# gMLP's output bias taken into the bf16 rows of the value bias, in an eight-core two-layer trunk

**Profile.** One profiled execution on the slowest core, in us unless ns is written; L12 is line 12 of the kernel. 1 busy time (PEld: TensorE's weight loads), 2 busy tenths in 40 slices (PEclk: granted clock), 3 DMA queues, 4 the chain that ended last, 5 costly groups with the idle time before them and its releaser, 6 DMA issues. The chain is left out here.

```text
span 858.1 us, 8505 instructions; the slowest of 8 cores (837.4 to 858.1 us)
## 1 busy us (share of the span) xinstructions
PE 565.6 (66%) x2922; PEld 230.2 (27%) x2931; DVE 492.0 (57%) x1109; ACT 223.7 (26%) x471; POOL 418.8 (49%) x442
## 2 busy tenths in 40 slices
PE   7999999966665443444333478878784556455665
PEld 2557985533321010100000024322452101001111
DVE  5757879477576776869684520020358556464441
ACT  4745875222102201120121042130331202012010
POOL 6239100056556665556665745454017765535553
PEclk9998899988777555555555589989996655565558
DMA  9999979989999999999999999989989999999996
GB/s 265 329 341 331 310 220 331 338 268 325 327 320 323 334 325 321 331 325 328 326 328 321 326 324 321 310 266 321 302 300 302 327 324 327 318 334 319 319 323 240
DMA packets 64814, 269.62 MB, mean 314 GB/s; under 512 B 7720, under 2 KB 8104, under 8 KB 58500
## 3 DMA queue, kind: packets, MB, share of 16 engines
q0 software_dynamic: 55392, 201.39, 72.3%
q1 hardware_dynamic: 9152, 67.50, 23.9%
q10 hardware_dynamic: 228, 0.19, 0.1%
HBM read 268.79 MB, written 0.26 MB: 314 GB/s over the span
## 5 line engine op out<-in xcount | busy, mean ns | idle before, releaser
L494 POOL DMA_INDIRECT arena<-in_u_table,arena x192 | 182.8, 952 | 283.2 <-DVE arena L1015 131.1
L1544 PE MATMUL acc<-raw,arena 128*64 128x512 f32 x424 | 164.2, 868 | 124.0 <-DMA raw<-in_v_table,arena 118.3
L1091 DVE SCALAR_TENSOR_TENSOR arena<-arena,mid 128x1024 f32<-128x1024 f32 x128 | 156.0, 1218 | 119.0 <-DMA arena<-in_u_table,arena 114.5
L1544 PE MATMUL acc<-arena 128*64 128x512 f32 x344 | 131.2, 854 | 105.5 <-DMA arena<-in_v_table,arena 105.3
L506 POOL DMA_INDIRECT raw<-in_v_table,arena x106 | 100.4, 947 | 62.0 <-issue 26.4
L731 ACT ACTIVATE arena<-arena 128x4 f32<-128x4 f32 x48 | 9.9, 205 | 393.3 <-DVE arena L1091 393.3
L506 POOL DMA_INDIRECT arena<-in_v_table,arena x86 | 82.6, 960 | 45.3 <-issue 19.0
L803 DVE TENSOR_TENSOR wsp<-raw,wsp 128x2048 bf16<-128x2048 f32 x36 | 85.8, 2413 | 23.6 <-ACT wsp L540 23.3
L1544 PEld LDWEIGHTS acc<-raw,arena 128*64 128x64 f32 x424 | 31.9, 176 | 248.6 <-issue 190.9
L1544 PEld LDWEIGHTS acc<-arena 128*64 128x64 f32 x344 | 26.1, 173 | 196.8 <-issue 184.8
L1091 DVE SCALAR_TENSOR_TENSOR arena<-arena,pair 128x1024 f32<-128x1024 f32 x48 | 58.5, 1219 | 31.6 <-DMA arena<-in_u_table,arena 31.2
(11 more groups left out here) (308 smaller groups left out, 633.0 us busy)
## 6 DMA issues: line engine op xcount, KB each, us to landing
raw<-in_stream SPq DMA_DIRECT2D x38, 1024.0 KB, 10.3
raw<-in_stream SPq DMA_DIRECT2D x6, 2048.0 KB, 19.8
wsp<-in_stream SPq DMA_DIRECT2D x5, 2048.0 KB, 16.9
arena<-in_u_table,arena POOLq DMA_INDIRECT x192, 17.3
raw<-in_stream SPq DMA_DIRECT2D x4, 512.0 KB, 10.7
raw<-in_v_table,arena POOLq DMA_INDIRECT x106, 16.9
arena<-in_v_table,arena POOLq DMA_INDIRECT x86, 16.0
xres<-in_x_main SPq DMA_DIRECT2D x1, 512.0 KB, 4.5
```

Source lines behind the costliest of these rows:

```text
L494: pool.indirect_dma_start(u_rows[g % U_RING], None, u_tables[layer], bass.IndirectOffsetOnAxis(ap=expert[:, r, k:k + 1], axis=0)) \
L1091: nc.vector.scalar_tensor_tensor(u_rows[g % U_RING], u_rows[g % U_RING], 1.0, x_, ALU.mult, ALU.mult, accum_out=dots[:, r, k:k + 1]).then_ ...
L1544: mm = nc.tensor.matmul(acc_[OWN * half:OWN * half + OWN, :], diag[v % DIAGS], v_row(layer, v)[:, 512 * half:512 * half + 512], start=laye ...
```

**Timings so far.**

| what | before |
|---|---|
| time, median of 3 | 853.71 us (853.37 to 857.6) |
| the profiled execution's own time | 859.92 us |
| its span (slowest core, core 6) | 858.1 us |
| spans of the 8 cores | 837.4 to 858.1 us |
| TensorE busy, matmul | 565.6 us, 66% |
| VectorE / ScalarE / GpSimd busy | 57% / 26% / 49% |
| TensorE busy from 20 to 30 us | 8.22 of 10 us |
| TensorE busy from 40 to 60 us | 19.65 of 20 us |
| TensorE busy from 80 to 120 us | 40.00 of 40 us |
| TensorE busy from 200 to 400 us | 101.36 of 200 us |
| DMA engines, mean share from 200 to 400 us | 1.00, 325 GB/s |

**Reference program.**

```python
def chunk_gmlp(h, w_in, b_in, ln_g, ln_b, w_s, b_s, w_out, b_out):
    z = jax.nn.gelu(h @ w_in + b_in)               # 1024 -> 6144
    u, v = z[..., :GMLP_HALF], z[..., GMLP_HALF:]
    v = layernorm(v, ln_g, ln_b)
    ...
    v = jnp.einsum('gij,bnjgc->bnigc', w, v) + b_s.T[None, None, :, :, None]
    y = u * v.reshape(B, S, GMLP_HALF)
    return y @ w_out + b_out                       # 3072 -> 1024, added to x
```

**Patch.** The output bias becomes two more rows (of 512) beside the six of the value bias, so GpSimd's pieces stand on 24 partitions and the picking matrix has eight columns of 128. The output bias is then two bf16 products of 24x128 by 24x512, placed at the end of chunk 0; the main bias product of chunk 0 goes behind the edge products. Loads: b_s is first on ScalarE's queue, then the value bias and output bias three times each (the value bias was on GpSimd's queue), and the columns (gains and biases by partition) last.

```diff
+NB = NV + 2
@@ gpsimd, bias_pieces
-                pool.wait_ge(sem("vbias_loaded"), 16 * 3)
+                pool.wait_ge(sem("vbias_loaded"), 16 * 6)
...
-                nc.gpsimd.tensor_copy(bias_pick, pick.unsqueeze(2).broadcast_to([3 * NV, NV, P])) \
+                nc.gpsimd.tensor_copy(bias_pick, pick.unsqueeze(2).broadcast_to([3 * NB, NB, P])) \
...
-            for r in range(3):
-                pool.dma_start(bias_rest[NV * r:NV * (r + 1), :], v_bias.rearrange("(c n) -> c n", c=NV)) \
-                    .then_inc(sem("vbias_loaded"), 16)
@@ scalar
+            act.dma_start(spread_row[:, :], b_s).then_inc(sem("bs_loaded"), 16)
+            for r in range(3):
+                act.dma_start(bias_rest[NB * r:NB * r + NV, :], v_bias.rearrange("(c n) -> c n", c=NV)) \
+                    .then_inc(sem("vbias_loaded"), 16)
+                act.dma_start(bias_rest[NB * r + NV:NB * (r + 1), :], rows[0].rearrange("(c n) -> c n", c=2)) \
+                    .then_inc(sem("vbias_loaded"), 16)
             act.dma_start(cols[:, :], columns).then_inc(sem("cols_loaded"), 16)
-            act.dma_start(spread_row[:, :], b_s).then_inc(sem("bs_loaded"), 16)
-            act.dma_start(bias_row[:, :], rows[0:1, :]).then_inc(sem("rows_loaded"), 16)
@@ tensor, v_chunk
-                        if c == 0 and i == 0 and k == 4:
-                            out_bias()
...
-                if c == 0:
-                    pe.wait_ge(sem("bias_split"), 7)
-                    pe.wait_ge(sem("chunk_at"), 3)
-                mm = nc.tensor.matmul(bank, bias_pick[:, c, :], bias_rows, start=False, stop=True)
-                mm.then_inc(sem("v_mm"), 1)
+                def main_bias():
+                    nc.tensor.matmul(bank, bias_pick[:, c, :], bias_rows, start=False, stop=True).then_inc(sem("v_mm"), 1)
                 if c == 0:
                     pe.wait_ge(sem("hT_lo"), 3)
+                else:
+                    main_bias()
...
+                if c == 0:
+                    pe.wait_ge(sem("bias_split"), 7)
+                    pe.wait_ge(sem("chunk_at"), 3)
+                    main_bias()
...
+                if c == 0:
+                    out_bias()
@@ tensor, out_bias
-                pe.wait_ge(sem("rows_loaded"), 16)
                 for half in range(2):
-                    nc.tensor.matmul(accs[half], ones[0:1, :], bias_row[0:1, 512 * half:512 * half + 512],
+                    nc.tensor.matmul(accs[half], bias_pick[:, NV + half, :], bias_rows,
                                      start=True, stop=True).then_inc(sem("out_bias"), 1)
```

More of the change, by code:

```diff
@@ L90, in build @@
         wide = sb("wide", [P, D])
-        bias_row = wide[0:1, :]
         gain_b = sb("gain_b", [P, D])
@@ L97, in build @@
         row_at = sb("row_at", [P, 2])
-        chunk_at = sb("chunk_at", [P, NV])
+        chunk_at = sb("chunk_at", [P, NB])
         iota16 = sb("iota16", [P, TOPK])
@@ L148, in build @@
         heTf = vm[:, D:D + 512].rearrange("p (k t) -> p k t", k=KT)
[L151 to L154, removed]
+        bias_rest = mix_add_flat[0:3 * NB, 0:512]
+        bias_part = vm[0:3 * NB, HALF // 2:HALF // 2 + 256].bitcast(BF16)
+        bias_rows = arena[0:3 * NB, y_at:y_at + 256].bitcast(BF16)
+        bias_pick = arena[0:3 * NB, y_at + 256:y_at + 256 + NB * P // 2].bitcast(BF16).rearrange("p (c t) -> p c t", c=NB)
         a = Area()
@@ L404, in bias_pieces @@
                     nc.gpsimd.affine_select(out=row_at[:, n:n + 1], in_=row_at[:, n:n + 1], pattern=[[0, 1]],
-                                            compare_op=ALU.is_ge, fill=0.0, base=-NV * (n + 1),
+                                            compare_op=ALU.is_ge, fill=0.0, base=-NB * (n + 1),
                                             channel_multiplier=1).then_inc(sem("pool_chain"), 1)
                 pool.wait_ge(sem("pool_chain"), 5)
-                pool.wait_ge(sem("vbias_loaded"), 16 * 3)
+                pool.wait_ge(sem("vbias_loaded"), 16 * 6)
                 for m in range(2):
@@ L411, in bias_pieces @@
                     pool.wait_ge(sem("bias_split"), 3 * m + 1)
-                    nc.gpsimd.tensor_scalar(bias_part, bias_part, row_at[0:3 * NV, m:m + 1], None, ALU.mult) \
+                    nc.gpsimd.tensor_scalar(bias_part, bias_part, row_at[0:3 * NB, m:m + 1], None, ALU.mult) \
                         .then_inc(sem("bias_split"), 1)
@@ L417, in bias_pieces @@
                 nc.gpsimd.tensor_copy(bias_rows, bias_rest).then_inc(sem("bias_split"), 1)
-                pick = chunk_at[0:3 * NV, :]
-                nc.gpsimd.tensor_tensor(pick, ident[0:3 * NV, 0:NV], ident[0:3 * NV, NV:2 * NV], ALU.add) \
+                pick = chunk_at[0:3 * NB, :]
+                nc.gpsimd.tensor_tensor(pick, ident[0:3 * NB, 0:NB], ident[0:3 * NB, NB:2 * NB], ALU.add) \
                     .then_inc(sem("chunk_at"), 1)
                 pool.wait_ge(sem("chunk_at"), 1)
-                nc.gpsimd.tensor_tensor(pick, pick, ident[0:3 * NV, 2 * NV:3 * NV], ALU.add).then_inc(sem("chunk_at"), 1)
+                nc.gpsimd.tensor_tensor(pick, pick, ident[0:3 * NB, 2 * NB:3 * NB], ALU.add).then_inc(sem("chunk_at"), 1)
                 pool.wait_ge(sem("chunk_at"), 2)
-                nc.gpsimd.tensor_copy(bias_pick, pick.unsqueeze(2).broadcast_to([3 * NV, NV, P])) \
+                nc.gpsimd.tensor_copy(bias_pick, pick.unsqueeze(2).broadcast_to([3 * NB, NB, P])) \
                     .then_inc(sem("chunk_at"), 1)
@@ L1563, in own_attention @@
                 if v == 64:
-                    pe.wait_ge(sem("rows_loaded"), 16 * 3)
+                    pe.wait_ge(sem("rows_loaded"), 16 * 2)
                     pe.wait_ge(sem("dot_done0"), TOPK * (OWN_TURNS[-1] + 1))
```

**Outcome.** Run time stayed within half a per cent, down by 0.39%.

The changed kernel took 850.86 us, the median of 16 runs (the kernel before, run beside it, 853.16 us). The ratio is 0.9961, with a 95% interval of 0.9944 to 0.9978: faster by 0.39%, or 3.3 us (1.9 to 4.8). Two of the 16 runs after, 870.08 and 873.95 us, fell in a slower state of the chip and stay out of the ratio. The two medians lie 2.3 us apart, the means of the other runs 3.4 (854.0 and 850.6 us).

A forecast was written before the change was run, and what follows sets the result against it. TensorE was taken to set the gMLP's pace, with retrieval after it. Chunk 0's terms, 2.3 + 1.8 - 0.8 - 1.0, gave about 2.3 us saved, so 851.3 us, range 848.3 to 854.6 us.

The forecast's parts named there:

- the four terms: In chunk 0: 2.3 us sooner products plus 1.8 wait, less 0.8 bf16 products and 1.0 clock, about 2.3 us gained.
- The main products: Chunk 0 without the float32 output bias: products 5 to 8 end about 17.7 us, so the later sixteen start 2.3 us sooner.
- The late start: Start of chunk 0: the second quarter's cast and products 5 to 8 leave about 1.5 us of room for a later norm.
- My fear: Columns landing at 13 us or later delay the first product and all behind, near 856 us; slower by over 0.5%: 0.07.
- The wait: Ahead of chunk 0's main bias: TensorE's wait for GpSimd's last copy goes, 1.8 us gained; edge products cover its end.
- The 1.78 us: Wait read from the profile before: TensorE held for GpSimd's last copy ahead of chunk 0's main bias, counted as removed.
- The clock: Chunk 0's product rate may double no sooner, as TensorE now idles between weight quarters; 1.0 us left for it.
- The bf16 products: Output bias in chunk 0: two bf16 products added, about 0.4 us each, 0.8 us lost.
- The rest of the argument: TensorE paces the gMLP and retrieval starts only afterwards, so savings before chunk 1 reach the end almost whole.

**Why the prediction was right.**

I had predicted 851.3 us with a range of 848.3 to 854.6, from a gain of about 2.3 us in the gMLP's first chunk. The time was 850.86 us, and chunk 1 started 2.1 us sooner in the mean over eight cores. The path, the meeting of TensorE and GpSimd at the end of chunk 0, was right. The closeness of the number is partly luck: of the four terms none had the right size, two steps were wrong (the value bias did not come sooner, the wait was one core's), and the errors cancelled.

**The main cause.** Two paths meet at the end of chunk 0: TensorE's products, and GpSimd's bias rows. The change shortened the first (a float32 product of 3.8 us went out, 0.6 us of bf16 came in) and moved the point where they meet 2.8 us later, behind the edge products. In this kernel each half was needed. With the float32 product put back alone, chunk 1 began 2.0 us later and the kernel took 0.9991 of the time before (0.9968 to 1.0014). With the main bias product alone put back ahead of the edge products, it began 1.8 us later and the kernel took 1.0002 (0.9975 to 1.0029). The first shows TensorE's path as the longer, the second GpSimd's. What is shown is where chunk 1 starts; both intervals of the time overlap that of the change.

In order of time, the means over sixteen cores before and eight after make up the 2.1 us so: the 24 main products ended 1.7 us sooner, the wait at the main bias was 0.85 us shorter, the edge products 0.3 us shorter, the bf16 products added 0.6 us, and 0.2 us went where the edge products now waited for VectorE.

**The main products: forecast 2.3 us sooner, less 1.0 for the clock, so 1.3; measured 1.7.** The last of the 24 ended at 23.01 us instead of 24.70. In chunk 0 the high halves of the weights are rounded in four quarters, and each lets two of the first eight products go. My reason was that the last quarter, rounded only at 16.79 us, would eat part of the 3.78 us, and it held. With the columns' load alone put back in front, so that the first product started at 12.59 us, TensorE waited 1.4 us for rounded weights in the mean, and the last product ended at 22.99 us. From the first product to chunk 1, the wait at the main bias taken off, the kernel needed 15.66 us before, 12.39 after, and 15.07 with the float32 product put back.

**The late start: forecast at nothing within 1.5 us of room, and as the way to a slower kernel, near 856 us.** The columns, now last in the queue, let VectorE begin at 13.2 us in the mean, where it began at 10.7 before, and the first product came at 14.66 instead of 12.65 us. I had named this, and it happened on every core, but it cost TensorE's path nothing that can be seen: 23.01 against 22.99 us with the columns in front. The late start fell into a wait for weights that an early start would have had. My fear left that out. With the float32 product put back, which fills that wait, the last of the 24 ended at 26.16 us, 1.5 us later than before.

**The wait: forecast 1.8 us gained; measured 0.85, and 0.3 behind it.** The 1.78 us was one core's. Over sixteen cores of before the wait was 1.22 us, from 0 to 4.70, and after it was 0.37, one core still waiting 2.96. I had expected none. The edge products behind a long wait had taken 4.2 to 4.5 us on three cores of before, so that their mean was 3.11 us; after it was 2.81. The forecast also had the value bias come some microseconds sooner from ScalarE's queue; it came at 10.7 us against 10.8, so that step failed outright. And it read the 2.77 us of GpSimd's last copy as the copy's size and scaled it to 3.7 us. On twelve of sixteen cores before it took 0.81 to 0.82 us, and 2.76 to 2.97 us on the four where it ran beside VectorE's split; after it took 1.03 us on six cores and 1.38 on two.

**The clock: forecast 1.0 us lost; measured none.** I allowed for a later rise because TensorE idles between quarters. The rate of the main products doubled, from 0.43 to about 0.22 us each (1.2 and 2.4 GHz), at 19.5 us in the mean after and at 22.3 us before, and the last twenty took 6.02 us instead of 6.50. With the columns in front the rate doubled at 20.9 us, behind more of the waits that I had feared. What sets the moment is not shown.

**The bf16 products: forecast 0.8 us; measured 0.6.**

The time moved by 3.3 us with an interval from 1.9 to 4.8, and the medians by 2.3; both agree with 2.1, and whether there is more than that stays open. The rest of the argument held: after chunk 1 begins, the gMLP takes about 121.4 us on most cores, before and after, and the last gMLP product came 2.0 us sooner. Behind it the cores spread: of two with that product at 147.1 and 148.5 us one ended at 835.3 and the other at 846.7 us. So the core that starts latest need not be the slowest, and in one execution the retrieval can hide 2 us of the start or add to it.

**The late columns are not a loss here.** With the columns' load alone put back in front, the kernel took 1.0007 of the time before (0.9969 to 1.0046). The bias rows then reached GpSimd 0.9 us later, five of eight cores waited 2.1 to 5.0 us, and chunk 1 began at 29.5 us instead of 27.4; the whole difference is the longer wait at the main bias, 2.37 us in the mean against 0.37. Near the point where GpSimd's last steps meet VectorE's split of chunk 1, a microsecond of lateness can cost nearly five: in one profile of before, value-bias rows that came 1.1 and 1.25 us later made the main bias 4.8 us later on two cores. It need not: on core 5 of the same profile they came 1.5 us later and the main bias 1.2 us, as the picking sums were still done ahead of the split. With GpSimd's picking matrix alone built early, in the kernel before, no core waited, chunk 1 began 1.6 us sooner and the kernel took 0.9971 (0.9939 to 1.0004).

**What to carry to other kernels.**

Where two engines' paths meet, price a change on both, and over all cores: a wait read from one core may be anything from 0 to 5 us on the next, and a part that looks like the whole gain may be worth nothing alone. A start that comes late costs nothing as long as it falls into a wait that is there anyway; ask what an early start would meet. Small steps of GpSimd that depend on nothing late belong ahead of its first wait, not in the stretch where VectorE reads two large operands: here that took the wait of TensorE away on all eight cores, though the gain in time was not clear of noise. A load moved up a queue moves another one down; look up who waits for that one.

**What the runs showed of the hardware.**

- GpSimd's steps came mostly in two lengths: the picking sums 0.19 to 0.20 us alone and 2.12 to 2.27 us where they started beside VectorE's 128x2048 split, itself 2.3 us long (0.53 to 0.64 us beside VectorE's subtraction of 128x512). Its chain from the first step on the rows to the end of the last took 13.2 to 14.1, 15.4 to 16.0 or 17.4 to 18.1 us over all cores of the profiles with the picks last, in jumps of about 2 us.
- The float32 product with one row of input, 512 columns to 128 partitions, twice, took 3.78 us, and 1.98 to 2.00 us on three cores of the kernel with only the main bias product moved, where the clock was up early. Two bf16 products over 24 rows, which carry three bf16 pieces of each number, took 0.60 us, and 1.03 us where the granted clock was 0.50 behind a stall of 3.8 to 5.0 us. The 48 edge products took 2.81 us, and 4.2 to 4.5 us behind some stalls of 2.4 to 4.7 us.
- The columns' load, 52 KB, issued eighth at 3.4 to 3.6 us, let VectorE begin at 11.8 to 15.4 us over the eight cores; issued first, at 0.82 us, it held VectorE up on none.
